# Second tile's norm taken while the weights load, later modulation slabs held back, and 56 readerless matmuls ahead of the first gate projection

**Profiler page.** One profiled execution on the slowest core, in us unless ns is written; L12 is line 12 of the kernel. 1 busy time (PEld: TensorE's weight loads), 2 busy tenths in 40 slices (PEclk: granted clock), 3 DMA queues, 4 the chain that ended last, 5 costly groups with the idle time before them and its releaser, 6 DMA issues.

```text
span 1857.5 us, 38618 instructions; the slowest of 8 cores (1847.2 to 1857.5 us)
## 1 busy us (share of the span) xinstructions
PE 1699.9 (92%) x13649; PEld 979.4 (53%) x13649; DVE 971.7 (52%) x2637; ACT 817.2 (44%) x1532; POOL 98.0 (5%) x180
## 2 busy tenths in 40 slices
PE   1499967787999999999999999999999999999997
PEld 0255535564555555555555555555555555555443
DVE  2377656765555565555555655555555555543210
ACT  2677534543553355335433553355335433542210
POOL 3110011100000000000000000000000000000000
PEclk9999987887999999999999999999999999999998
DMA  9998676897223522342234223422342234224543
GB/s 193 222 211 185 137 119 197 144 203 201 103 104 126 173 104 103 125 171 103 103 125 171 103 103 126 171 103 103 126 171 103 103 126 159 92 92 143 179 155 122
DMA packets 49545, 260.09 MB, mean 140 GB/s; under 512 B 5712, under 2 KB 9712, under 8 KB 25680
## 3 DMA queue, kind: packets, MB, share of 16 engines
q1 hardware_dynamic: 25872, 172.79, 27.3%
q0 software_dynamic: 23488, 84.84, 20.6%
HBM read 260.99 MB, written 34.48 MB: 159 GB/s over the span
## 4 chain that ended last, share of the span: by engine, by line
PE 78%; DMA 7%; ACT 5%; DVE 5%; issue 4%; POOL 1%; DVEq 0%; ACTq 0%; POOLq 0%; SPq 0%
PE psp L461 22%; PE psp L483 22%; PE psp L235 13%; PE psp L445 6%; PE psp L317 6%; DMA sb_h2T<-w_ada 2%; ACT sb_uT L612 2%; DMA wdn_s<-sb_uT 2%; DMA wdn_s<-sb_fs 2%; DMA sb_fs<-wup_s 1%; PE psp L413 1%; ACT sb_sq L612 1%; PE psp L435 1%; PE psp L425 1%; ACT sb_PmA L612 1%
## 5 line engine op out<-in xcount | busy, mean ns | idle before, releaser
L461 PE MATMUL psp<-sb_h2T,sb_fs 128*128 128x512 bf16 x2048 | 477.1, 380 | 6.6 <-DMA sb_fs<-wup_s 6.4
L483 PE MATMUL psp<-sb_uT,sb_fs 128*128 128x512 bf16 x2048 | 473.5, 379 | 0.0
L461 PEld LDWEIGHTS psp<-sb_h2T,sb_fs 128*128 128x128 bf16 x2048 | 193.0, 98 | 207.7 <-issue 9.3
L483 PEld LDWEIGHTS psp<-sb_uT,sb_fs 128*128 128x128 bf16 x2048 | 193.4, 98 | 201.1
L612 ACT ACTIVATE sb_uT<-psp 128x512 bf16<-128x512 f32 x288 | 171.9, 597 | 247.9 <-PE psp L461 239.7
L942 DVE SCALAR_TENSOR_TENSOR sb_xr<-psp,sb_modT,sb_xr 128x128 f32<-128x128 f32 (+1 forms) x320 | 119.9, 424 | 271.6 <-PE psp L445 148.8
L235 PE MATMUL psp<-sb_win,sb_hT 128*128 128x512 bf16 (+3 forms) x1056 | 235.3, 369 | 0.6 <-DVE sb_vf L947 0.4
L932 DVE TENSOR_TENSOR sb_uT<-sb_uT 128x512 bf16<-128x512 bf16 x256 | 108.3, 423 | 220.0 <-ACT sb_uT L612 219.7
L235 PEld LDWEIGHTS psp<-sb_win,sb_hT 128*128 128x128 bf16 (+1 forms) x1056 | 105.3, 101 | 107.3 <-issue 11.6
L612 ACT ACTIVATE sb_sq<-sb_xr 128x1024 f32<-128x1024 f32 x48 | 99.1, 2065 | 110.1 <-DVE sb_rs L952 88.9
L445 PEld LDWEIGHTS psp<-sb_PmA,sb_wout 128*128 128x128 bf16 x2112 | 121.2, 98 | 13.2
(11 more groups left out here) (214 smaller groups left out, 1763.8 us busy)
## 6 DMA issues: line engine op xcount, KB each, us to landing
sb_fs<-wup_s SPq DMA_DIRECT2D x64, 1024.0 KB, 4.9
sb_fs<-wdn_s SPq DMA_DIRECT2D x64, 1024.0 KB, 5.2
sb_xr<-xp SPq DMA_DIRECT2D x8, 2048.0 KB, 13.8
sb_xb<-xmb SPq DMA_DIRECT2D x32, 512.0 KB, 6.3
ym<-sb_xr POOLq DMA_DIRECT2D x64, 256.0 KB, 4.4
sb_xr<-xm POOLq DMA_DIRECT2D x12, 1024.0 KB, 7.3
sb_fs<-w_ada POOLq DMA_DIRECT2D x24, 256.0 KB, 42.0
sb_h2T<-w_ada POOLq DMA_DIRECT2D x24, 256.0 KB, 33.2
```

Source lines behind the costliest of these rows:

```text
L461: i = e.matmul(pb, lhsT=fs[q % 2][:, kc, (s % 4) * 128:(s % 4 + 1) * 128], rhs=h2T[u % 2][:, kc, :], start=(kc == 0), stop=(kc == KC - 1))
L483: i = e.matmul(pb, lhsT=w[:, j, :], rhs=uT[:, j, :], start=(j == 0), stop=(j == 31))
```

**Old kernel.**

| what | us |
|---|---|
| median of 3 runs | 1856.33 (1855.93 to 1859.53) |
| the profiled execution's own time | 1859.1 |
| its span on the slowest core, core 1 | 1857.5 |
| spans of the eight cores | 1847.2 to 1857.5 |
| TensorE busy | 1699.9 (92% of the span) |
| VectorE busy | 971.7 (52%) |
| ScalarE busy | 817.2 (44%) |

**Patch.** It touches the prologue alone, in five places.

- TensorE: `n1p(0)` stands behind `mod(0)`, and `n1p(1)`, formerly in the loop of tile 0, behind `mod(1)`. After `mod(3)` come 56 matmuls of 128 x 128 on the identity, whose sum nobody reads. In tile 0 no `n1p` is left; in tiles 1 and 2 `n1p(t + 1)` stands behind the first key matmuls; from tile 3 on it is as before.
- ScalarE: the squares of tile 1 stand before `pre_rs(0)`, and `pre_rs(1)` before `pre_pass(0)`. In tile 0 no squares stand between the steps; all four of tile 2 come at its end. In tiles 1 and 2, `pre_rs(t + 1)` stands behind the first `pre_k`, the first three squares of tile t + 2 behind a `pre_k` each, and `pre_pass(t + 1)` whole behind the last `pre_k`, with the fourth square behind it.
- VectorE: the sums of tile 1 and its `pre_h` stand ahead of the loop; in tiles 0 to 2 the `pre_r` and `pre_h` are spread anew.
- DMA: GpSimd's queue waits, behind `w_v`, for tiles 1 and 3 (`ld_xr1` at 32) before it issues slab 4. SyncE's queue waits for `w_v` before it issues tile 2, and `xb` 1, `xb` 2 and tile 3 stand behind that.
- `MODS`: slabs 4 to 7 are multiplied after tiles 1 to 4 instead of 0 to 3.

```diff
-            MODS = {0: [4], 1: [5], 2: [6], 3: [7], 5: [8], 6: [9, 10], 7: [11]}
+            MODS = {1: [4], 2: [5], 3: [6], 4: [7], 5: [8], 6: [9, 10], 7: [11]}
...
-            for j in range(2):
-                mod(j)
+            mod(0)
             n1p(0)
-            for j in range(2, 4):
-                mod(j)
+            mod(1)
+            n1p(1)
+            mod(2)
+            mod(3)
+            pb = ring("warm", "p_warm", 1)
+            for j in range(56):
+                i = e.matmul(pb[:, 0:128], lhsT=ident_b[:, :], rhs=ident_b[:, :], start=True, stop=True)
+            i.then_inc(S("p_warm"), 1)
...
-                if t + 1 < NPT:
+                if t + 1 < NPT and t >= 3:
                     n1p(t + 1)
                 pz(t)
...
+                    if b == 0 and t + 1 < NPT and t in (1, 2):
+                        n1p(t + 1)
...
-            pre_rs(0)
-            pre_pass(0, 0, KC)
             for b in range(4):
                 pre_sq(1, b)
+            pre_rs(0)
+            pre_rs(1)
+            pre_pass(0, 0, KC)
...
                 for b in range(4):
                     pre_k(t, b)
+                    if late and nxt and b == 0:
+                        pre_rs(t + 1)
+                    if late and nxt2 and b < 3:
+                        pre_sq(t + 2, b)
...
-                    if nxt:
+                    if nxt and not late:
                         pre_pass(t + 1, 2 * b, 2 * b + 2)
+                if late and nxt:
+                    pre_pass(t + 1, 0, KC)
                 if nxt2:
-                    pre_sq(t + 2, 2)
-                    pre_sq(t + 2, 3)
+                    for b in range(0 if t == 0 else 3 if late else 2, 4):
+                        pre_sq(t + 2, b)
...
             for b in range(4):
-                pre_h(0, b)
+                pre_r(1, b)
+            for t in range(2):
+                for b in range(4):
+                    pre_h(t, b)
...
+                if nxt and t == 1:
+                    pre_r(2, 2)
+                    pre_r(2, 3)
+                if nxt and t == 2:
+                    pre_r(3, 3)
                 if t > 0:
                     pre_chat(t - 1)
...
+                if late and nxt:
+                    pre_h(t + 1, 0)
                 pre_nf(t)
-                if nxt2:
+                if nxt2 and t > 0:
                     pre_r(t + 2, 0)
+                if late and nxt:
+                    pre_h(t + 1, 1)
                 pre_m(t)
+                if late and nxt:
+                    pre_h(t + 1, 2)
...
                 pre_g(t)
+                if late and nxt:
+                    pre_h(t + 1, 3)
+                if nxt2 and late:
+                    pre_r(t + 2, 1)
...
                 pre_v(t, 3)
+                if nxt2 and t == 2:
+                    pre_r(t + 2, 3)
+                if nxt2 and t == 0:
+                    pre_r(2, 0)
+                    pre_r(2, 1)
...
             e.dma_start(out=win[:, :, C_V:C_V + 512], in_=wv_d).then_inc(S("ld_wv"), 16)
+            e.wait_ge(S("ld_xr1"), 16 * (min(4, NPT) // 2))
             for j in range(4, 8):
                 load_wa(j)
...
                 e.wait_ge(S("d_hp"), 4 * (t - 2) + 4)
+                if t == 2:
+                    e.wait_ge(S("ld_wv"), 16)
                 e.dma_start(out=xr[t % 2][:], in_=xp_d[t]).then_inc(S("ld_xr%d" % (t % 2)), 16)
```

More of the change, by code:

```diff
@@ L824, in scalar_program @@
             act(knb[:, :, :, :], knf[:, :].rearrange("p (k d) -> p k d", d=64).unsqueeze(2).to_broadcast([128, 2, 2, 64]), AF.Copy, "a_ckb")
-            pre_rs(0)
-            pre_pass(0, 0, KC)
             for b in range(4):
                 pre_sq(1, b)
+            pre_rs(0)
+            pre_rs(1)
+            pre_pass(0, 0, KC)
             for t in range(NPT):
                 nxt, nxt2 = t + 1 < NPT, t + 2 < NPT
-                if nxt:
+                late = t in (1, 2)
+                if nxt and t >= 3:
                     pre_rs(t + 1)
                 pre_g(t)
-                if nxt2:
+                if nxt2 and t >= 3:
                     pre_sq(t + 2, 0)
@@ L1285, in vector_program @@
             gammas(0, gn1T, 8)
-            for b in range(4):
-                pre_r(1, b)
             for t in range(NPT):
                 nxt, nxt2 = t + 1 < NPT, t + 2 < NPT
+                late = t in (1, 2)
                 pre_z(t)
-                if nxt:
+                if nxt and t >= 3:
                     pre_h(t + 1, 0)
```

**Forecast.** It took weights' arrival, the prologue's norm and projection loop, and the first feed-forward slab to set the end in turn. Lead 10.2 at `n1p(4)`, less 0.7 and 0.9, gave 8.6 us: 1847.7 us, range 1842 to 1855.

**Effect.** Change in run time: -0.32%.

The changed kernel took 1851.43 us in the median of 36 runs, the kernel before on the same chip 1857.53 us in 36 (six of either 36 are disturbed and far longer; the medians include them, the ratios don't). The ratio is 0.9968, with a 95% interval of 0.9958 to 0.9979: 3.9 to 7.8 us faster. The forecast was 8.6 us and 1847.7 us, with a range of 1842 to 1855. Sign and range hold; the gain is some 2.5 us smaller than forecast, and the reason given for it was in part the wrong one.

The account below looks back on a forecast made before the run.

Parts of the forecast that it names:

- (a): At the prologue's front, with tile 2 held back, slab 3 comes at 51.6 and `w_v` at 65.2 (64.1 to 70.4).
- Rival B: Slab 3 keeps its date; `w_v` comes at 71.4, the lead falls to 2.4, time 1854 us; chance 0.10.
- (b): Tile 0's gate projection, `pz(0)`, starts at about 59.2 instead of 76.00.
- (c): 56 matmuls between `mod(3)` and `pz(0)` take 3.1 to 6.2 us, hidden under the pass; higher clock worth at most 2, uncounted.
- (d): Tile 2 is late next: landing at 75.4, `n1p(2)` at 84.5, TensorE idle 4.5 us before it; lead 10.9.
- the 1.6 that the prediction named as a doubt: If slab 4's first quarter stood ahead of `w_v`, holding it back would make the lead at `n1p(2)` 12.5, not 10.9.
- Tiles 1 and 2: In their new order, `pz(2)` at 101.8 and `n1p(4)` at 128.5 instead of 138.65: lead 10.2.
- tile 5: Its load lands at 133.6, 2.2 us after it is wanted; 1.56 lies in ScalarE's idle wait, leaving -0.7.
- The clock: Idling before `n1p(2)` may bring TensorE's lower clock level back; priced at -0.9 us, ends 0 and 4.
- Rival D: TensorE's clock falls in the long waits of tiles 1 and 2, staying at 1.2 GHz for both: 1873 us; chance 0.05.
- Rival C: The gain ends in the cast weights' stores; the first feed-forward matmul stays at 449.62: 1856 us; chance 0.10.
- F: The held tile 2 is so late that nothing is won, for instance 19 us instead of 10.1: 1857 us; chance 0.05.

**Why the prediction was right or wrong.**

**(a) Slab 3 right, `w_v` too late.** `mod(3)` has a mean of 51.0 after, and of 50.8 to 52.0 in the six other kernels with the tile hold, against 51.6. Its cause, tile 2's traffic, is shown in the old order by the two holds (56.9 to 51.8; the slab hold, taken away in the new order, moves `mod(3)` by only 0.7), and in the new order by the two kernels without the tile hold, 62.4 and 63.1. Rival B, that the slab keeps its date, falls. `w_v`, though, landed at 62.5 on average (61.6 to 64.0), 2.7 before the 65.2 forecast and outside the 64.1 to 70.4 on all eight cores: it came 5.2 us behind `w_k`, where (a) took 6.8.

**(b) The gate projection, right:** a mean of 58.6 against 59.2.

**(c) The 56 matmuls, size right, worth wrong.** They took 4.55 us on core 2 and 6.10 on core 5 of another kernel, inside the 3.1 to 6.2 given. They were counted as nothing "because of (d)". Taken out, `n1p(2)` stands 1.5 us further behind `pz(0)`, inside the "at most 2 us" that (c) named and then dropped.

**(d) What is late next: this step failed.** Two parts of it. Tile 2's load was sized at 10.1 us from loads that had a twin beside them; it took 8.1 on core 2 and 9.2 on the mean of the cores (7.7 to 10.7). And the list of what waits between tile 2 and `n1p(2)` had squares and sums as one block of 9.0 us from the earlier trace rows, taken from a tile in which nothing else stood on VectorE. The landing came 3.6 us before its forecast on average (71.8 against 75.4), 2.7 by the earlier `w_v` and 0.9 by the load; on core 2 it was 71.7, and the tile lay ready for 1.25 us before ScalarE took it up. In the new order two of the sums stand behind the last `pre_v` of tile 0, in plain sight in the diff, and I priced squares to norm without it. So the sentence "whatever happens to slab 3, the pass and the 56 matmuls within 4.5 us is therefore hidden" is wrong in the changed kernel: these things are on the path, and the landing is not, if by as little as 0.6 us on core 1. The date came out all the same, 83.8 on average and 85.29 on core 2 against 84.5: from landing to norm it is 12.0 us on average and not 9.0, on core 2 with the 1.25 and 2.94 us of waiting, and my landing was too late by about as much. That is luck. The lead of 11.0 for 10.9 says nothing for the mechanism; the run with the sums moved does, and it says VectorE.

By the rule on the order of a ring's descriptors, holding slabs 4 to 7 gives `w_v` nothing. The trace agrees for slab 3, whose `mod(3)` without the slab hold is at 51.7, within the spread of the kernels with it. For `w_v` it doesn't: without the slab hold `w_v` lands 6.5 us behind `w_k` (6.0 to 6.9 over the cores), with it 5.2 (5.0 to 5.7), as in the five other kernels that hold the slabs (means of 5.1 to 5.3). That is 1.3 us, most of the 1.6 that the prediction named as a doubt and left out of its sum. More of what the hold buys is on the other queue, tile 2's 7.7 to 10.7 us instead of 13.2 to 14.2. The page is "DMA: Bandwidth & Descriptors" of the Trainium skill, section "Queues, rings and completion order".

**Tiles 1 and 2, part right and short in size.** From `n1p(2)` to `pz(2)` the forecast was 17.3. (Its steps as listed add up to 17.1.) On core 2 it is 17.43; cores 4 and 5, whose norm ran at the lower clock, took 19.9 and 20.1, and core 7, where the clock fell just behind the norm (granted 0.50 from 83.9 to 87.3), 19.0. The mean is 18.3. From `pz(2)` to `n1p(4)` 26.7 was forecast and the mean is 27.3. On core 2, whose two tile loads of 14.17 and 13.88 us are in the chain of waits,

```profile
96.70 14.17 DMA sb_xr<-xp
...
120.14 13.88 DMA sb_xr<-xp
```

the 14.3 for tile 4 was near (13.5 to 15.8 over the cores). Tile 3 was reckoned to land at 87.5; 5.2 MB at 2.1 MB in 8.1 us, as the prediction has it, would make 85.4, and it landed at 82.6, so that it cost nothing either way. So the lead of 8.7 at `n1p(4)`, not 10.2, is the 1.0 by which tile 1 is longer (the clock, below, which the sum took off only behind this mark) and 0.6 behind it. What follows to `pz(7)` cost 0.4; -0.7 was forecast for tile 5, for which ScalarE waits 1.79 us at 134.16 above. At `pz(7)` the lead is 8.3 for 8.6.

**The clock, sign right.** `n1p(2)` on core 5 of the changed kernel and the keys behind it:

```profile
82.27 2.05 PE L260 MATMUL psp<-sb_PmA,sb_ones_f 128*128 128x512 f32 x2 [3.43 <-DVE sb_PmA L967]
84.11 3.62 PE L235 MATMUL psp<-sb_win,sb_uT 128*128 128x512 bf16 x8
```

The granted clock from 82.3 to 87.7 is 0.50 there, half of full speed, that is 1.2 GHz. The norm takes 2.05 us for 1.10, nearly double, and the eight 512-column matmuls 3.62, as the 3.57 of the earlier trace rows. Two of eight cores show it at `n1p(2)` (cores 4 and 5), two at `n1p(4)` (cores 0 and 5, both 2.04), and two more are between the levels there (1.52 and 1.57). Cores 4 and 5 lose about 2.5 us in tile 1, more than the 0.9 counted, since the keys are hit as well; the mean of the stretch is 0.9 above that of cores 1 to 3, which is what was counted for the whole. That both long waits would end at 1.2 GHz, the reading of "activity releases the throttle" from the Trainium skill's page "TensorE: Matmul & The Clock Gate", section "What's actually happening", was thus true of a few cores only. Rival D, two tiles at that level, didn't happen: the mean granted clock of the eight cores was 0.9715 before and 0.969 after.

**The lead and the end.** Rival C was that the stores of the cast weights take the gain. Over all the kernels the lead on before at `pz(7)` comes out at the first feed-forward matmul and in the mean span: 8.3, 7.3, 6.5 for the change; 3.5, 3.4, 3.6 without the slab hold; 11.2, 11.0, 11.2 with the sums early; 13.0, 13.4, 13.5 with the squares early; and the losses too, -8.7, -9.1, -9.3 without the tile hold. So C falls; the change itself is the run that loses most on the way, 1.8 us, and where those go I can't say from one profile of it. All these leads are taken against one execution of the kernel before, whose mean span of 1850.5 was long for it (1848.4 over 34). Over all executions the change is worth 3.8 us on the mean core (the two sides from different runs) and, by the medians, 6.1 on the slowest. That the first is below 6.5 is at least in part the long profile of before; why the slowest core gains more than the mean stays open. Core 1, on which the sum was made, was 7.0 us above its kernel's mean span (1857.5 against 1850.5), but only 0.9 above at `mod(3)` and 5.2 at the first feed-forward matmul, so its lateness was mostly not the prologue's, and the prologue's sum on it was fair.

**The side that was not among the rivals.** D, and a tail of F, were all that was given for a slower kernel. The mechanism that exists, the new order without its hold, makes it 0.35 to 0.47% slower, by the traffic of (a) with tile 3's added. The hold stood in the diff, so it did not happen, but what the hold was for was seen only from its good side.

**What to carry to other kernels.**

When work is moved earlier, look up the place of *every* engine's part of it in the new order: a square on ScalarE is worth nothing until its sum on VectorE is released, and that sum may stand behind an instruction that waits for a third engine. An early use frees a buffer early, and the next load then starts into the traffic of what was meant to be first; hold it with a wait on that transfer. A slack that is worked out from one late transfer should be checked against a second candidate for the same wait before other parts of the change are priced at nothing.
